# A recurrent decoder trunk with retrieved experts: table u copied in DRAM to pair order ahead of its stage

**Trace summary.** One profiled execution on the slowest core, in us unless ns is written; L12 is line 12 of the kernel. 1 busy time (PEld: TensorE's weight loads), 2 busy tenths in 40 slices (PEclk: granted clock), 3 DMA queues, 4 the chain that ended last, 5 costly groups with the idle time before them and its releaser, 6 DMA issues. The chain is left out here.

```text
span 3918.3 us, 67836 instructions
## 1 busy us (share of the span) xinstructions
PE 3604.8 (92%) x26536; PEld 3444.8 (88%) x26536; DVE 2874.9 (73%) x5547; ACT 1580.1 (40%) x2912; POOL 1396.7 (36%) x874
## 2 busy tenths in 40 slices
PE   7996888989998999999999978998999899999998
PEld 7984778988997899999989956898889889999998
DVE  6455655899986646888864387589989665688886
ACT  4221323335564543333332254323557454333333
POOL 0000001366666664333520000135665666434331
PEclk9998899999999999999999988999999999999999
DMA  7521135278999998999962232526899999899995
GB/s 224 180 72 45 52 103 102 64 212 276 297 275 332 318 286 311 387 368 372 358 221 87 80 115 71 109 62 207 275 293 275 330 325 298 305 383 377 387 375 198
DMA packets 616319, 921.56 MB, mean 235 GB/s; under 512 B 68057, under 2 KB 516178, under 8 KB 595522
## 3 DMA queue, kind: packets, MB, share of 16 engines
q1 hardware_dynamic: 460948, 564.03, 45.6%
q0 software_dynamic: 78336, 285.25, 20.2%
q10 hardware_dynamic: 76718, 67.96, 6.3%
HBM read 801.10 MB, written 111.56 MB: 233 GB/s over the span
## 5 line engine op out<-in xcount | busy, mean ns | idle before, releaser
L3081 PE MATMUL ps<-h_parts,u_parts 128*128 128x384 f32 x6144 | 1142.9, 343 | 36.5 <-POOL u_parts L2423 29.5
L3081 PEld LDWEIGHTS ps<-h_parts,u_parts 128*128 128x128 f32 x6144 | 1088.0, 193 | 44.1 <-POOL u_parts L2423 43.0
L2423 POOL TENSOR_TENSOR u_parts<-u_turned,u_parts 128x1024 fp32r<-128x1024 f32 x256 | 612.7, 2394 | 508.9 <-ACT u_parts L2418 507.8
L3533 PE MATMUL ps<-w_parts,v_parts 128*128 128x384 f32 x4080 | 730.2, 336 | 12.2 <-DVE w_parts L3325 12.2
L3533 PEld LDWEIGHTS ps<-w_parts,v_parts 128*128 128x128 f32 x4080 | 712.5, 189 | 13.4 <-DVE v_parts L3302 13.4
L3334 POOL DMA_INDIRECT row_places<-in_peer_v_dram,row_index x256 | 397.4, 1552 | 611.5 <-DVE row_sums L3348 570.8
L2418 ACT CAST u_parts<-u_turned 128x1024 fp32r<-128x1024 f32 x256 | 268.8, 1050 | 418.2 <-DVE u_turned L2410 417.9
L2410 DVE STREAM_TRANSPOSE u_turned<-u_rows 128x1024 f32<-128x1024 f32 x256 | 316.9, 1239 | 104.4 <-DMA u_rows<-in_peer_u_dram 66.0
L3533 PE MATMUL ps<-first_w,first_v 128*128 128x384 f32 x2064 | 375.0, 336 | 7.0 <-PEq L2982 6.2
L3533 PEld LDWEIGHTS ps<-first_w,first_v 128*128 128x128 f32 x2064 | 362.0, 189 | 7.9 <-issue 6.7
L3348 DVE SCALAR_TENSOR_TENSOR row_sums<-row_places,row_hidden,row_sums 128x1024 f32<-128x1024 f32 x252 | 322.4, 1279 | 17.2 <-DMA row_places<-in_peer_v_dram,row_index 16.1
(11 more groups left out here) (682 smaller groups left out, 5672.9 us busy)
## 6 DMA issues: line engine op xcount, KB each, us to landing
u_rows<-in_peer_v_dram SPq DMA_DIRECT2D x86, 1024.0 KB, 11.3
u_rows<-in_peer_u_dram ACTq DMA_DIRECT2D x512, 128.0 KB
u_rows<-in_peer_u_dram SPq DMA_DIRECT2D x512, 128.0 KB
gate_matrices<-h SPq DMA_DIRECT2D x48, 1024.0 KB, 10.7
gates<-gate_matrices SPq DMA_DIRECT2D x32, 1536.0 KB, 10.6
u_turned<-hidden_tiles SPq DMA_DIRECT2D x256, 192.0 KB, 8.7
v_rows<-in_peer_v_dram SPq DMA_DIRECT2D x42, 1024.0 KB, 10.5
arena<-in_ada_w_dram SPq DMA_DIRECT2D x32, 1024.0 KB, 7.0
```

Of the source, the lines that this page charges most:

```text
L2423: s.nc.gpsimd.tensor_tensor(q.uTs[:, (n + 1) % 3, 1], q.uT[:, n % 2], q.uTs[:, (n + 1) % 3, 0].bitcast(F32), ALU.subtract).then_inc(q.u_re ...
L3081: ins = mm(ps[:, n % 2, 0:TD], q.uTs[:, (n + 1) % 3, wp, k, :], q.hs[:, xp, k, 0:TD], start=k == 0 and (wp, xp) == (0, 0), stop=k == DT - ...
L3533: ins = nc.tensor.matmul(ps[:, o, 0:TD], q.vs[n % 3][:, vp, o * P:(o + 1) * P], q.ws[n % 3][:, wp, 0:TD], start=n == 0 and (vp, wp) == (0, ...
```

**Starting point.**

- time, median of 3 runs: 3914.95 us (3911.12 to 3918.79)
- the profiled execution: 3920.18 us, its span 3918.3 us
- granted TensorE clock, mean: 0.958
- TensorE busy: 3604.8 us (92%)
- VectorE busy: 2874.9 us (73%)
- ScalarE busy: 1580.1 us (40%)
- GpSimd busy: 1396.7 us (36%)
- DMA: 921.56 MB, mean 235 GB/s
- packets: 616319, of them 516178 under 2 KB

**Reference program.**

```python
def _peer(h, w_q, keys, u_tab, v_tab):
    ...
        q = (xb @ w_q).astype(f32).reshape(P_BLOCK, P_HEADS, 2, P_DKEY // 2)
        s = jnp.einsum('thcd,hckd->thck', q, keys.astype(f32))
        s_top, i_top = lax.top_k(s, P_TOPK)
        ...
        gate = jax.nn.softmax(best, axis=-1)
        u = jnp.take(u_tab, experts, axis=0)
        act = jax.nn.gelu(jnp.einsum('thkd,td->thk', u, xb).astype(f32))
        vv = jnp.take(v_tab, experts, axis=0).astype(f32)
        return jnp.einsum('thk,thkd->td', gate * act, vv)
```

**Change tried.** Table u of a layer is copied inside DRAM, during that layer's mixer and `peer_start`, into a new tensor `u_by_pairs`, in which a pair has 8 KB for each of the 128 partitions in one piece. The copy is 128 transfers of 512 KB in pieces of 1 KB (`lay`), all on SyncE's queue, put behind the loads of weights. In `peer_hidden` a pair is then one transfer of 1 MB on SyncE's queue, and ScalarE issues none.

The copies stand in these places. Layer 0: 3 behind each block of projection weights that is loaded inside the stage, 20 in the mLSTM stage ahead of the store of its state, 12 behind the loads of the lora weights, and 22 in `rwkv_chunks`, where SyncE waits for each before the next. Layer 1: 3 behind each block of weights from the third on, 6 behind each block of modulation weights. In both layers what is left is spread over the last 12 of 16 steps of `peer_start`.

```diff
+        s.relay.lay(sp, 3)
...
+MLSTM_LAID, HGRN_LAID = 20, 6
...
+            s.relay.lay(sp, MLSTM_LAID)
             sp.wait_ge(s.ml_carried.sem, s.ml_carried.at(TT))
             sp.dma_start(s.out[2].rearrange("o b h k v -> k (o b h) v"), e.C[:, TT - 1]).then_inc(s.stored.sem, 16)
...
+CHUNKS_LAID = 22
...
+        @block.sync
+        def _(sp):
+            for _ in range(CHUNKS_LAID):
+                s.relay.lay(sp, 1)
+                s.relay.wait_last(sp)
...
-        dve.wait_ge(q.u_loaded[slot].sem, q.u_loaded[slot].at(128 * (pair // 2 + 1)))
+        dve.wait_ge(q.u_loaded[slot].sem, q.u_loaded[slot].at(16 * (pair // 2 + 1)))
...
-def load_u(s, q, eng, layer, pair, half):
-
-    u_dram = s.io["peer_u"][layer].rearrange("(b p a j) (c f) -> a c p b j f", b=4, p=32, j=TJ, c=4)
+RANGES, RANGE = 4, 16
+
+
+class Relay:
+
+
+    def __init__(self, s):
+        self.s, self.layer, self.next = s, 0, 0
+        self.laid, self.full = s.peer.hid_loaded, []
+        self.pairs = s.nc.dram_tensor("u_by_pairs", [NK // TJ, P, 4, TJ, 256], F32).ap()
+
+    def lay(self, sp, count):
+        s = self.s
+        if not self.next:
+            self.full = [sem.at(16 * 32) for sem in self.laid]
+        src = s.io["peer_u"][self.layer].rearrange("(b p a j) (c f) -> a c p b j f", b=4, p=32, j=TJ, c=4)
+        dst = self.pairs.rearrange("a (c p) b j f -> a c p b j f", c=4)
+        for _ in range(count):
+            part, rest = self.next // 32, self.next % 32
+            c, b, j = rest // (4 * TJ), rest // TJ % 4, rest % TJ
+            these = slice(RANGE * part, RANGE * part + RANGE)
+            sp.dma_start(dst[these, c, :, b, j, :], src[these, c, :, b, j, :]).then_inc(self.laid[part].sem, 16)
+            self.next += 1
+
+    def wait_last(self, eng):
+        part, done = (self.next - 1) // 32, (self.next - 1) % 32 + 1
+        eng.wait_ge(self.laid[part].sem, self.full[part] - 16 * (32 - done))
+
+    def wait(self, eng, pair):
+        part = pair // RANGE
+        eng.wait_ge(self.laid[part].sem, self.full[part])
...
+def load_u(s, q, eng, pair):
+
     slot = pair % 2
-    for j in range(TJ):
-        for c in (2 * half, 2 * half + 1):
-            eng.dma_start(q.u[32 * c:32 * c + 32, slot, :, j, :], u_dram[pair, c][:, :, j]).then_inc(
-                q.u_loaded[slot].sem, 16)
+    if pair % RANGE == 0:
+        s.relay.wait(eng, pair)
+    eng.dma_start(q.u[:, slot].rearrange("p b j f -> p (b j f)"),
+                  s.relay.pairs[pair].rearrange("p b j f -> p (b j f)")).then_inc(q.u_loaded[slot].sem, 16)
...
                 if k in (8, 10):
-                    load_u(s, q, sp, layer, (k - 8) // 2, 0)
+                    load_u(s, q, sp, (k - 8) // 2)
+                if k > 3:
+                    s.relay.lay(sp, (32 * RANGES - s.relay.next) // (HC - k))
...
-                if k in (8, 10):
-                    load_u(s, q, act, layer, (k - 8) // 2, 1)
...
-                for pair in range(2, NK // TJ):
-                    if n == max(0, TJ * pair - 5):
-                        act.wait_ge(q.turned.sem, q.turned.at(TJ * (pair - 1)))
-                        load_u(s, q, act, layer, pair, 1)
...
                         sp.wait_ge(q.turned.sem, q.turned.at(TJ * (pair - 1)))
-                        load_u(s, q, sp, layer, pair, 0)
+                        load_u(s, q, sp, pair)
...
+    def laid(sp, b):
+        if b >= 2:
+            s.relay.lay(sp, 3)
...
             for i in range(o.mods.count):
                 o.mods.load(sp, i)
+                s.relay.lay(sp, HGRN_LAID)
...
         sp.dma_start(e.lora[:, 2, :], s.io["rwkv_g2"][0]).then_inc(s.loaded.sem, 16)
+        s.relay.lay(sp, 12)
```

More of the change, by code:

```diff
@@ L2424, in low_u, with close @@
                               ALU.subtract).then_inc(q.u_ready.sem, 1)
-def load_u(s, q, eng, layer, pair, half):
-    u_dram = s.io["peer_u"][layer].rearrange("(b p a j) (c f) -> a c p b j f", b=4, p=32, j=TJ, c=4)
+RANGES, RANGE = 4, 16
[22 more added lines that the diff above has]
+        eng.wait_ge(self.laid[part].sem, self.full[part])
+    def close(self):
+        assert self.next == 32 * RANGES
+        for sem in self.laid:
+            sem.close(16 * 32)
+        self.layer, self.next = self.layer + 1, 0
+def load_u(s, q, eng, pair):
     slot = pair % 2
-    for j in range(TJ):
-        for c in (2 * half, 2 * half + 1):
-            eng.dma_start(q.u[32 * c:32 * c + 32, slot, :, j, :], u_dram[pair, c][:, :, j]).then_inc(
-                q.u_loaded[slot].sem, 16)
+    if pair % RANGE == 0:
+        s.relay.wait(eng, pair)
+    eng.dma_start(q.u[:, slot].rearrange("p b j f -> p (b j f)"),
+                  s.relay.pairs[pair].rearrange("p b j f -> p (b j f)")).then_inc(q.u_loaded[slot].sem, 16)
 def high_q(s, q, act, i):
@@ L2745, in peer_hidden @@
     eq4 = lambda ap: ap.rearrange("p h (k a) -> p h k a", a=TOPK)
+    s.relay.close()
     gbuf = q.gbuf.rearrange("p (o a j t) -> p o a j t", o=2, t=GT, j=GJ)
@@ L3267, in peer_hidden @@
         q.ss_stored[i].close(32)
-        q.u_loaded[i].close(128 * NK // TJ // 2)
+        q.u_loaded[i].close(16 * NK // TJ // 2)
         q.gates_stored[i].close(16 * QUADS // 8)
@@ L3680, in ahead @@
             o.mods.load(sp, i)
-    split_stage(s, s.proj, groups, True, ahead, cleared, dve_later=masked, scaled_here=True)
+    def laid(sp, b):
+        if b >= 2:
+            s.relay.lay(sp, 3)
+    split_stage(s, s.proj, groups, True, ahead, cleared, dve_later=masked, scaled_here=True, sp_each=laid)
     s.block_made.close(len(LEVELS) - 1)
@@ L4344, in build @@
         q.hid_loaded = [Signal(s, f"hid_loaded{i}") for i in range(4)]
+        s.relay = Relay(s)
         even_layer(s, Buffers(s.bufs.arena))
```

**Outcome.** Run time went down by 0.54%.

The changed kernel takes 3895.31 us (median of 4 runs, 3894.86 to 3895.85) against 3914.59 us for the kernel before (4 runs). The ratio is 0.9946, with a 95% interval from 0.9931 to 0.9960: 19 us faster, where 45 us were forecast.

The account below looks back on a forecast made before the run. TensorE was taken to set the pace on u, held up by full DMA engines through VectorE's waits. 3915 - 70 (idle time and clock) + 25 (copies) = 3870 us, 8 times in 10 between 3810 and 3940.

Parts of the forecast that it names:

- the sign: Whole kernel: faster by over 0.2%, chance 0.68; within 0.2%, 0.08; slower by over 0.2%, 0.24.
- the one from 8 KB pieces to the gathers: Stretch on u: 64 MB of u in 8 KB instead of 1 KB pieces leaves the DMA engines more room for gathers.
- DMA engines full at a share of 0.97 reach TensorE through VectorE's waits: Stretch on u: TensorE's weight loads wait for ScalarE and GpSimd (45.9, 22.6 us), which follow VectorE's waits (33.5, 55.5 us).
- half of the 63 us of idle TensorE: Stretch on u, layer 0: half of TensorE's idle time goes, with better clock 35 us a layer, 70 us in all.
- ScalarE's 256 issues of u a layer: Stretch on u: removing these issues, 453 ns each, 116 us, relieves ScalarE in the chain ahead of both TensorE waits.
- the copies cost 25 us: Mixers: 128 copies a layer, about 2.8 us each, about 350 us a layer; 25 us in all for delayed loads and stores.

**Why the forecast had the sign right and the size wrong.**

The main cause of the measured gain is the shape of the transfers of u. Before, each went to 32 of the 128 partitions; the change made it one transfer to all 128. That alone, with the same 1 KB pieces read from the same table on the same queues and no copy (the blocks of u then lie where the products don't look for them, so the values are wrong but the work is the same), made the kernel 1.11% faster (3869.45 us, ratio 0.9889): a piece took 49 to 52 ns instead of 58 to 62, and the two stretches on u went from 1451.5 to 1407.2 us. The change reached only 0.54%, 19 us where 45 were forecast, because its 8 KB pieces gave most of that back: with 1 KB pieces in the same single transfer the kernel took 3865.34 us, ratio 0.9869. In shares of 3915 us the single differences come to -43 us for the spread, about -11 us for freeing ScalarE and issuing one transfer for eight, +30 us for the 8 KB pieces and +7 us for the copies: -17 us, where -21 us by the ratio was measured (19 us by the medians). Each of these carries an interval, of 5 us either way for the copies and of some 8 to 12 us for the others.

The step that failed is the one from 8 KB pieces to the gathers: larger pieces were to leave the DMA engines more room for the gathered rows, and by that half of TensorE's idle time, 35 us a layer, was to come back. VectorE's wait for gathered rows moved little (92.8 to 83.5 us in layer 0, 88.5 to 87.9 in layer 1), its wait for u fell (33.5 to 12.9 and 32.5 to 8.0 us), and 15.9 and 11.6 us came back. The sign came out right in the main through the spread over the partitions, which was no part of the forecast; that is luck.

Point by point:

- **That DMA engines full at a share of 0.97 reach TensorE through VectorE's waits: right.** When the gathers of rows of u, in the changed kernel, moved an eighth of their bytes, with VectorE's work unchanged, the kernel took 3817.31 us, 78 us less than the change, and in the second half of the stretch of layer 0 TensorE was busy 306.59 of 310.30 us.
- **That the 8 KB pieces leave the engines more room for the gathers: wrong, and this was the first reason given for the gain.** The DMA share did fall (from 0.96 to 0.87 in the second half), but in the same single transfer 1 KB pieces were 30 us better at a share of 0.92. VectorE's waits for gathered rows, 92.8 us in layer 0 before, were 83.5 us with 8 KB and 72.3 us with 1 KB pieces. These two kernels also differ in the order of the copy in DRAM; but eight wide transfers of 1 KB pieces from the copy as the change lays it took 3879.20 us, with 74.3 us of that wait, so the gain doesn't need the other order, and the size of the pieces is what is left as its reason. An 8 KB piece took 356 ns in one go and a 1 KB piece 50; that a gathered row's packet has to wait behind the longer one fits this, but that mechanism is argued, not shown.
- **That half of the 63 us of idle TensorE go, 35 us a layer with some clock, 70 in all: the term that was mis-sized.** Measured were 15.9 and 11.6 us, 27.5 in all. The half was a guess with no price behind it. In layer 0 next to nothing came back in the first 360 us of the stretch, and TensorE's idle time went from 63 to 47 us (727.1 - 664.5 and 711.2 - 664.4).
- **That ScalarE's 256 issues of u a layer stand in front of both of TensorE's waits: a smaller part.** The spread alone gained its 43 us with these issues left in place and ScalarE still 21.0 us in "issue" before its one-hots (25.0 before). With wide transfers from the copy, eight a pair of which ScalarE issued four, the kernel took 3879.20 us against 3865.34 us with one on SyncE. With before's transfers to 32 partitions the move of the issues did harm: all on SyncE's queue gave 3972.45 us. There the transfers to the lower and to the upper half of the partitions no longer ran at the same time; that this is the reason is argued, as no run had two queues at work on one half.
- **That the copies cost 25 us: too much by about 18.** With the copies and the old loads the kernel was 7 us slower (2 to 12 by the interval), and outside the stretches on u the changed kernel is only 2.2 us longer. A copy of 512 KB landed in 8.6 us, not in the 2.8 that the forecast derived, but up to the queries of layer 0 the kernel grew by only 6.4 us, and the mixer of layer 1 shrank by 2.4.

The forecast never looked at which partitions a transfer filled, though the old load, with its slices of 32, was in the diff. That a narrow transfer is slow shows in order: 16 partitions with 8 KB pieces, 686 to 720 ns a piece; all partitions, 356 ns; and for 1 KB pieces 76 ns where transfers to 32 partitions follow each other on one queue, 58 to 62 where two such queues run, 48 to 52 with all 128. The Trainium skill, page SBUF — State Buffer, section Door 1: The DMA port swizzle, states that partitions 0 to 31 reach 8 of the 16 ports on the DMA side, 0 to 63 no more than these, and 64 to 127 the other 8. These runs agree with that: the gain from 32 to 128 partitions with the pieces and queues held, the loss when lower and upper partitions no longer run side by side, and about twice the time per piece with 16 partitions. No run here shows the ports themselves.

**What to carry to other kernels.**

Look at the destination partitions of each transfer before its piece size or its queue: one that fills all 128 at once moved 1 KB pieces in 48 to 52 ns instead of 58 to 76. Here the time was gained with no copy, by another assignment of rows to partitions alone; a kernel that also computes the right values from that assignment was not run. Count the completion packets as well: a source that begins with a dimension of 4 left, by these packets, 12 of the 16 engines out here. And when small gathers share the engines with a bulk load, larger pieces in the bulk load need not be a gain: measure them against the wait for the gathers.

**What the runs showed of the hardware.**

- A transfer whose source began with a dimension of 4 used 4 of the 16 DMA engines by its completion packets (4 instead of 16): stretches on u of 1082 and 1079 us instead of 727 and 724, and 4624.64 us in all. This is as the Trainium skill has it on the page DMA: Bandwidth & Descriptors, section Why a DMA increments its semaphore by 16 and not by 1: the number of engines is the largest up to 16 that divides the slowest dimension on both sides.
- Larger pieces made the kernel slower while they made the DMA engines less busy: 3895.31 us at a share of 0.87 with 8 KB, 3865.34 us at 0.92 with 1 KB.
- Two queues moved u faster than one with the same narrow transfers (pieces of 58 to 62 against 76 ns, 56 us of the kernel). They filled different halves of the partitions; that this is why is argued.
- Copying 134 MB inside DRAM beside the mixers cost 2 to 12 us in all, although each copy of 512 KB took 8.6 us to land.
